# Scan sums, gatings, turns and evacuations placed elsewhere among the engines; wider weight slots; a matmul loop ahead of the first transposes

## The chip, the cores and the metric

The kernel runs on one core of one Trainium2 chip. The metric is the device time of one execution in microseconds (us). TensorE (PE) multiplies, VectorE (DVE), ScalarE (ACT) and GpSimd (POOL) do the element-wise work, SyncE (SP) issues most of the DMAs.

## The reference, cut to what matters

Two transformer blocks run one after the other on 512 tokens of width 1024, in float32. The parts that the change touches:

```
# block 1, token mixer: two scans over the sequence, each forward and backward
h_q, h_f_fwd, h_f_bwd, h_i, h_g, m_q, m_k, m_v, m_o, gates = split(rmsnorm(x) @ w_in + b_in)
o_h = hgrn2_scan(q, k_fwd, v, lf_fwd) + flip(hgrn2_scan(flip(q), ...))     # S_t = diag(f_t) S_{t-1} + k_t v_t^T
hgrn_out = head_rmsnorm(o_h) * silu(h_g)
qk = silu(dwconv(concat(m_q, m_k)))
h_m = mlstm_scan(q, k, v, ig, log_fg) + flip(mlstm_scan(flip ...))         # num / max(|den|, exp(-m))
mlstm_out = head_rmsnorm(h_m) * sigmoid(m_o)
x = x + concat(hgrn_out, mlstm_out) @ w_out
x = x + cross_attention(x, mem); x = x + squared_relu_mlp(x)
# block 2
proj = rmsnorm(h) @ w_in_2                       # windowed attention, gated linear attention, two gates
y_att = windowed_gqa(rope(q), rope(k), v) @ w_branch_attn
y_gla = (rmsnorm(gla(q, k, v, decay)) * silu(gr)) @ w_branch_gla
h = h + (sigmoid(g_att) * y_att + sigmoid(g_gla) * y_gla) @ w_out_2
h = h + expert_choice_ffn(rmsnorm(h))            # 16 experts, 64 tokens each
h = rmsnorm(h + sigmoid(rmsnorm(h) @ w_ple_gate) * (p @ w_ple))
```

## The kernel before, in words

Each engine has a hand-written instruction list; semaphores tie the lists together. PE's list sets the order of the program. What the change touches:

**Products and their weights.** A product `product_steps` takes a weight panel of 1024 x 512 in four parts. Each part is loaded raw by DMA into one of four raw slots, split into a high and a low half (by POOL alone with two instructions, L708 and L709, or by ACT for the high half, L718, and POOL for the low half, L727 and in the scan L987), and multiplied in three passes. One step is one bank's share of a part, 6 matmuls of 128x512. The split halves lie in two slots in `shared_r`, and for the panels in the list `wide` in two more in `spare_r`. A slot may be overwritten when PE has used the part that lay there. Where the moving operand is just being made (`ready`), PE waits ahead of a part for all the columns that the part needs.

**The start.** `first_pe` waits for the identity matrix and transposes the normed rows of x, 32 transposes of 128x128, token tile by token tile as DVE scales them (L431). ACT makes the high halves of the turned columns (L761), DVE the low halves (L767), and the first product follows.

**The scan (`hg_pe`, `hg_act`, `hg_pool`, `hg_dve`).** HGRN2 goes over four chunks of 128 tokens, u = 0 to 3, forward and backward at once. A chunk has seven levels. For a level POOL writes the exponents (four subtractions of 128x256, L1003 and L1007), ACT takes the exponential (L928), DVE multiplies the query in (`query`, L1039), PE makes the scores (L873), and DVE copies them under the level's mask (`pairs`, L1047), which frees the bank. The scan has four banks, used in turn. Between the levels stand a chunk's own pairs, the turned keys (L877), the outputs and the states (L894; DVE takes the states in, L1087 and L1089). The keys of the next chunk need two sums, `keys_sum` (L972). ACT makes the next chunk's exponentials with `keys_of` (L914) and DVE adds them in `key_both` (L1052). PE fills in steps of the mLSTM projection (`proj_m`), whose banks ACT empties in `hg_evacuate` (L903).

**The mLSTM (`mix_pe`, `mix_act`, `mix_dve`).** For each of four heads DVE fills the decay matrix (`near`), weighs the scores (`weigh`, L1411 and L1413), and makes four cells (L1435 to L1440), each of which ends with the release of its bank; the cells of a head use two banks in turn. In head 0 each cell is followed by the product of a tile of the HGRN output with its gate (L1444), in head 1 by the product with the reciprocal of its root mean square (L1449). Ahead of the cells of head 3 DVE takes in two columns of the turned HGRN output (L767).

**Block 2.** After the q, k, v projection `proj_a`, PE runs eight steps of `proj_g` and then turns the rotated queries and keys (L2505). `gla_pe` runs the linear attention between the steps of `proj_r`; `gla_turn` then turns its normed output in two halves (L2046), and ACT and DVE bring it in for the product `ygla`. ACT squares the outputs of the chunks (`gla_squares`, L1858) and empties the banks of `proj_r` (L1851 and L1943).

## Time and profile before

| | |
|---|---|
| median of 3 runs | 1871.67 us (1871.23 to 1877.39) |
| the profiled execution, its own time | 1871.47 us |
| its span, first to last instruction | 1869.7 us |
| busy: PE, DVE, ACT, POOL | 97%, 42%, 29%, 52% of the span |
| mean granted TensorE clock | 0.995 |
| DMA | 335.83 MB, mean 180 GB/s |

The time outside the span is 1.8 us. Busy times are averages over stages with different limits. "Idle before" in a row is the time that the engine stood still ahead of that instruction, and behind the arrow stands what ended it.

### The profile page before, as it was taken

The numbers are of one execution on the slowest core, as the hardware profiler recorded it, in microseconds if no ns is written. First come the engines' busy times: TensorE is split into PE (matmuls) and PEld (weight loads), VectorE is DVE, ScalarE is ACT, GpSimd is POOL, SyncE is SP. The second block draws the span as 40 slices with busy tenths as digits, with TensorE's granted clock in tenths as the row PEclk, the third lists the DMA queues.
The fourth block names the chain that finished last, engine by engine and source line by source line (L and its number), as shares of the span: only waits on it lengthen the run. The fifth ranks groups of instructions, "written<-read, shape, count | busy, mean of one in ns | idle before, by whom it ended". The sixth has DMA issues, their size and how long they took to land.

```text
span 1869.7 us, 22394 instructions
## 1 busy us (share of the span) xinstructions
PE 1817.9 (97%) x9105; PEld 1346.8 (72%) x9105; DVE 782.6 (42%) x1154; ACT 549.4 (29%) x1037; POOL 978.1 (52%) x547
## 2 busy tenths in 40 slices
PE   7998999999999999999999999999999999999998
PEld 6887888788888888888777888878744444433456
DVE  4375777734524301422676565433221222221234
ACT  5534557522422101211233444332230000000025
POOL 6499958467378878897565896437500000000022
PEclk9999999999999999999999999999999999999999
DMA  6231125223123222333322322114999999999991
GB/s 210 86 90 46 46 79 181 68 68 109 39 91 92 100 101 91 102 113 92 114 79 69 90 90 83 53 57 148 387 385 410 428 427 427 428 428 427 421 373 56
DMA packets 82918, 335.83 MB, mean 180 GB/s; under 512 B 6528, under 2 KB 8320, under 8 KB 67712
## 3 DMA queue, kind: packets, MB, share of 16 engines
q1 hardware_dynamic: 79296, 322.47, 46.1%
q10 hardware_dynamic: 3520, 11.93, 1.7%
q8 instruction: 73, 1.20, 0.3%
q14 instruction: 29, 0.24, 0.0%
HBM read 328.08 MB, written 6.29 MB: 179 GB/s over the span
## 4 chain that ended last, share of the span: by engine, by line
PE 80%; POOL 7%; DMA 5%; DVE 4%; ACT 2%; issue 1%; SPq 0%; ACTq 0%; DVEq 0%; POOLq 0%
PE bank L669 52%; PE bank L2168 13%; PE bank L2205 3%; DMA arena<-in_w_exp_up 3%; POOL arena L1007 2%; PE bank L2187 2%; DMA shared<-in_w_exp_up 2%; POOL arena L1003 2%; PE bank L690 1%; POOL shared_r L987 1%; PE bank L2322 1%; PE bank L1192 1%; PE bank L1829 1%; PE bank L1840 1%; PE bank L1206 1%
## 5 line engine op out<-in xcount | busy, mean ns | idle before, releaser
L669 PE MATMUL bank<-shared_r 128*128 128x512 f32 (+2 forms) x3036 | 699.0, 387 | 5.6 <-DVE shared_r L767 1.8
L669 PEld LDWEIGHTS bank<-shared_r 128*128 128x128 f32 x3036 | 554.2, 188 | 122.9 <-issue 9.3
L708 POOL TENSOR_TENSOR shared_r<-shared,small 128x1024 fp32r<-128x1024 f32 (+1 forms) x134 | 260.4, 1943 | 244.4 <-PE bank L669 243.8
L709 POOL TENSOR_TENSOR shared_r<-shared,shared_r 128x1024 fp32r<-128x1024 f32 (+1 forms) x134 | 327.2, 2442 | 10.5
L708 POOL TENSOR_TENSOR spare_r<-arena,small 128x1024 fp32r<-128x1024 f32 x2 | 3.8, 1892 | 468.5 <-DMA arena<-in_w_ple_gate 468.5
L2168 PE MATMUL bank<-arena 128*64 128x512 f32 x624 | 186.6, 596 | 0.8 <-ACT arena L2260 0.5
L2168 PE MATMUL bank<-shared,arena 128*64 128x512 f32 x592 | 181.4, 602 | 6.0 <-DMA shared<-in_w_exp_up 2.9
L669 PE MATMUL bank<-shared_r,arena_r 128*128 128x512 f32 x624 | 146.0, 393 | 0.0
L669 PEld LDWEIGHTS bank<-shared_r,arena_r 128*128 128x128 f32 x624 | 117.8, 190 | 24.2
L2168 PEld LDWEIGHTS bank<-shared,arena 128*64 128x64 f32 x592 | 58.6, 139 | 91.2 <-issue 91.2
L2168 PEld LDWEIGHTS bank<-arena 128*64 128x64 f32 x624 | 59.9, 138 | 56.8 <-issue 55.6
L2306 DVE TENSOR_TENSOR rows<-bank,rows 128x512 f32<-128x512 f32 x16 | 17.0, 1064 | 191.8 <-PE bank L2168 190.1
L669 PE MATMUL bank<-shared_r,spare_r 128*128 128x512 f32 (+1 forms) x408 | 88.9, 372 | 0.0
L669 PE MATMUL bank<-spare_r,shared_r 128*128 128x512 f32 (+1 forms) x372 | 84.2, 382 | 1.7 <-DVE shared_r L767 1.1
L2705 ACT ACTIVATE arena<-arena 128x512 f32<-128x512 f32 x32 | 20.2, 632 | 219.4 <-DVE arena L2934 219.0
L669 PEld LDWEIGHTS bank<-shared_r,spare_r 128*128 128x128 f32 x408 | 71.7, 189 | 13.2
L708 POOL TENSOR_TENSOR spare_r<-shared,small 128x1024 fp32r<-128x1024 f32 (+1 forms) x30 | 61.3, 2044 | 34.5 <-PE bank L669 34.3
L709 POOL TENSOR_TENSOR spare_r<-shared,spare_r 128x1024 fp32r<-128x1024 f32 (+1 forms) x30 | 77.1, 2569 | 2.4
L669 PEld LDWEIGHTS bank<-spare_r,shared_r 128*128 128x128 f32 x372 | 66.7, 188 | 15.0 <-issue 2.8
L669 PE MATMUL bank<-arena_r,shared_r 128*128 128x512 f32 x312 | 72.7, 391 | 2.1 <-ACT arena L1943 1.8
L544 DVE SCALAR_TENSOR_TENSOR X<-bank,small,X 128x512 f32<-128x512 f32 x16 | 12.0, 748 | 138.6 <-PE bank L669 138.6
L669 PEld LDWEIGHTS bank<-arena_r,shared_r 128*128 128x128 f32 x312 | 58.1, 188 | 14.3 <-issue 2.5
(483 smaller groups left out, 2600.8 us busy)
## 6 DMA issues: line engine op xcount, KB each, us to landing
shared<-in_w_in SPq DMA_DIRECT2D x80, 512.0 KB, 3.6
shared<-in_w_exp_up SPq DMA_DIRECT2D x11, 2048.0 KB, 25.5
arena<-in_w_exp_down SPq DMA_DIRECT2D x11, 2048.0 KB, 30.1
arena<-in_w_exp_gate SPq DMA_DIRECT2D x10, 2048.0 KB, 31.2
shared<-in_w_exp_gate SPq DMA_DIRECT2D x9, 2048.0 KB, 20.8
arena<-in_w_exp_up SPq DMA_DIRECT2D x9, 2048.0 KB, 23.7
shared<-in_w_up SPq DMA_DIRECT2D x32, 512.0 KB, 3.7
shared<-in_w_down SPq DMA_DIRECT2D x32, 512.0 KB, 3.6
```

What stands on the lines that cost most here:

```text
L669: ins = pe.matmul(dst, W_, x_, start=first, stop=final)
L690: ins = pe.matmul(bank[:, :], x[b][:, k, j * P:(j + 1) * P], halves[a][:, kk, :], start=k == 0 and (a, b) == (0, 0), stop=k == KT - 1 and ...
L708: link(pool.tensor_tensor(hi, raw(p), small[:, 18:19].to_broadcast([P, hi.shape[1]]), ALU.add))
L709: pool.tensor_tensor(lo, raw(p), hi.bitcast(F32), ALU.subtract).then_inc(S_("w_split"), 1)
L987: eng.tensor_tensor(lo, raw(first + i), hi.bitcast(F32), ALU.subtract).then_inc(S_("w_split"), 1)
L1003: pool.tensor_tensor(hg_half(q, b, 1 - d), one, two, ALU.subtract)
L1007: ins = pool.tensor_tensor(hg_half(k, b, d), one, two, ALU.subtract)
L1192: bank_ready(pe.matmul(bank[:, :], COUT[:, 4 + h, s * P:(s + 1) * P], COUT[:, h, :], start=True, stop=True), n)
L2168: ins = pe.matmul(banks_[h][x_rows(e), :], stay, panel[:, at, h * 512:(h + 1) * 512], start=k == 0, stop=k == KT - 1)
L2187: ins = pe.matmul(bank[:, :], OHT[i % 2][:, j * P:(j + 1) * P], YPS[b][:, h * 512:(h + 1) * 512], start=b == 0, stop=b == 1)
L2205: ins = pe.matmul(bank[:, dd * P:(dd + 1) * P], XS[:, j, d * P:(d + 1) * P], OH[:, j].rearrange("p e c -> p (e c)"), start=j == 0, stop=j ...
L2705: link(act.activation(HR[:, f % 4, :], HR[:, f % 4, :], ACT.Square))
```

## The change

It edits nine places. (1) `wide`: the panels of `proj_g` and `proj_v` get four split slots where they had two. (2) `first_pe`: 18 matmuls of the identity with itself, of 128x128, stand ahead of the first transposes; their results are not read. (3) `product_steps`: the wait for a column of the moving operand stands ahead of the first matmul that reads it, where it stood ahead of the part. (4) `hg_act`: at level 3 ACT empties the projection's banks ahead of `keys_of`. (5) `hg_pool` and `hg_dve`: the two `keys_sum` instructions of a chunk go from POOL at level 4 to DVE ahead of `key_both`; POOL waits for them at the last level; POOL makes at most one low half of a weight part per level. (6) `hg_dve`: the masked copy of level 3 stands ahead of `key_both` and `query` of level 5. (7) `mix_dve`: three of the four gate products go ahead of `near(0)`, the fourth behind the cells of head 0; the four products with the reciprocal go behind the cells of head 1; the two columns of the turned HGRN output are taken in behind the second cell of head 3. (8) `gla_act`: the last evacuation goes ahead of the squares of chunk 0. (9) PE: the first half of the linear attention's output is turned after 8 of the remaining 12 steps of `proj_r`, the second half after 5 steps of `ygla`; it was 12 and 8.

```
@@ -294,7 +294,7 @@
         else:
             eng.wait_ge(part_used, parts[p]["signal"])
 
-    wide = [p for a, b in (("proj_h", "proj_m"), ("down1", "proj_g"), ("gatt", "ygla")) for w in range(PB[a], PB[b]) for p in panels[w]["parts"]]
+    wide = [p for a, b in (("proj_h", "proj_m"), ("down1", "ygla")) for w in range(PB[a], PB[b]) for p in panels[w]["parts"]]
     between = [p for w in range(PB["xk"], PB["out1"]) for p in panels[w]["parts"]]
     scanned = [p for w in range(PB["proj_m"], PB["proj_m"] + 3) for p in panels[w]["parts"]][:11]
     split_at, slot_user, last_in = {}, {}, [None] * 4
@@ -436,6 +436,7 @@
     def first_pe(pe):
 
         pe.wait_ge(S_("ident"), 1)
+        keep_busy(pe, BASE["norm_mix"] + KT - 1, 18)
         for j in range(ST):
             pe.wait_ge(S_("first_xs"), j + 1)
             for d in range(KT):
@@ -645,17 +646,16 @@
                 pe.wait_ge(raw_full[p % 4], 16 * (p // 4 + 1))
                 halves = [raw(p).rearrange("p (k n) -> p k n", k=part["kp"])]
                 pairs = ((0, 0),)
-            for kk in range(part["kp"] if ready is not None else 0):
-                if isinstance(ready, Hidden):
-                    pe.wait_ge(S_("ht_lo"), ready.first + part["k0"] + kk + 1)
-                else:
-                    bank_done(pe, ready[part["k0"] + kk])
             for g in range(panel["groups"]):
                 n = panel["base"] + g
                 opens = p == panel["parts"][0] and panel["opens"]
                 bank = bank_claim(pe, n) if opens else banks[BANK[n]]
                 for kk in range(part["kp"]):
                     k = part["k0"] + kk
+                    if g == 0 and isinstance(ready, Hidden):
+                        pe.wait_ge(S_("ht_lo"), ready.first + k + 1)
+                    elif g == 0 and ready is not None:
+                        bank_done(pe, ready[k])
                     for a, b in pairs:
                         if fm:
                             W_, x_ = halves[a][:, kk, g * P:(g + 1) * P], x[b][:, k, 0:toks]
@@ -934,8 +934,6 @@
                     act.activation(HKD[1], HKD[1], ACT.Exp).then_inc(S_("h_kd"), 1)
                     for d in range(2):
                         act.activation(EG_[2 * (u % 2) + d], CH[:, d, :, chunk_of(d, u), C], ACT.Exp)
-                elif l == 3 and u < ST - 1:
-                    keys_of(u + 1)
                 elif l == 5 and u:
                     if u >= 2:
                         bank_written(act, hg_bank["out", 1, u - 1])
@@ -943,6 +941,8 @@
                     c = chunk_of(1, u)
                     towards_end(HQD[1], hg_view(CH, 1, c), 1, c).then_inc(S_("h_eqd"), 1)
                 hg_evacuate(act, done, hg_seen(g))
+                if l == 3 and u < ST - 1:
+                    keys_of(u + 1)
                 split_hi(act, "proj_m", hi, min(14, hg_parts(hg_seen(g))))
             for d in range(2 if u < ST - 1 else 0):
                 n = hg_bank["keys", d, u]
@@ -1006,16 +1006,13 @@
                     one, two = (key, ref) if d else (ref, key)
                     ins = pool.tensor_tensor(hg_half(k, b, d), one, two, ALU.subtract)
                 ins.then_inc(S_("h_d"), 1)
-                hg_split_lo(pool, False, lo, min(14, hg_parts(hg_seen(g - 1))) if g else 1)
+                hg_split_lo(pool, False, lo, min(14, lo[0] + 1, hg_parts(hg_seen(g - 1))) if g else 1)
                 if l == 0 and u < ST - 1:
                     if u:
                         bank_written(pool, hg_bank["keys", 1, u - 1])
                     c = chunk_of(1, u)
                     pool.tensor_tensor(HKD[1], hg_view(CH, 1, c), NLK[:, 1, :, c * C:(c + 1) * C], ALU.subtract).then_inc(S_("h_w"), 1)
-                if l == 4 and u < ST - 1:
-                    if u:
-                        pool.wait_ge(S_("h_kd"), 2 * u - 1)
-                    keys_sum(pool, u + 1)
+                if l == NL - 1 and u < ST - 1:
                     pool.wait_ge(S_("h_w"), 2 * u + 3)
         hg_split_lo(pool, False, lo, 14)
         bank_written(pool, BASE["proj_m"] + 8)
@@ -1114,12 +1111,16 @@
             pairs(u, 2)
             for d in range(2 if u else 0):
                 state(d, u - 1)
+            pairs(u, 3)
             if u == 1:
                 dve.tensor_copy(FG[0:64, :], GZ[64:128, :]).then_inc(S_("fg"), 1)
             if u < ST - 1:
+                if u:
+                    dve.wait_ge(S_("h_kd"), 2 * u - 1)
+                dve.wait_ge(S_("h_w"), 2 * u + 2)
+                keys_sum(dve, u + 1)
                 key_both(u + 1)
             query(u, 5)
-            pairs(u, 3)
             query(u, 6)
             pairs(u, 4)
             for d in range(2 if u else 0):
@@ -1389,6 +1390,10 @@
         conv_taps(dve, link, 1, (0, 1, 3, 4))
         scan_half = MIX[:, :, 0:512].rearrange("p c (h x) -> p c h x", h=H)
         dve.wait_ge(S_("cols"), 1)
+        for t in range(ST - 1):
+            if t == 2:
+                dve.wait_ge(S_("conv"), 5)
+            dve.tensor_tensor(MIX[:, t, 0:512], MIX[:, t, 0:512], GATE[:, t, 0:512], ALU.mult)
 
         def near(h):
 
@@ -1424,10 +1429,10 @@
             if h + 1 < H:
                 bank_done(dve, score(h, ST - 1))
                 near(h + 1)
-            if h == H - 1:
-                for d in range(2):
-                    evac_lo(dve, BASE["turn_a"] + d, XTS[:, 1, d, :], XTS[:, 0, d, :], mix_gain(d))
             for t in range(ST):
+                if h == H - 1 and t == 2:
+                    for d in range(2):
+                        evac_lo(dve, BASE["turn_a"] + d, XTS[:, 1, d, :], XTS[:, 0, d, :], mix_gain(d))
                 n = cell_out(h, t)
                 bank = bank_take(dve, n)
                 den = bank[:, :].rearrange("p (d x) -> p d x", d=2)[:, :, C]
@@ -1438,18 +1443,14 @@
                 o = MIX[:, t, 512 + h * P:512 + (h + 1) * P]
                 link(dve.tensor_scalar(o, bank[:, 0:C], sm_a[:, 0:1], None, ALU.mult))
                 release_own(dve, dve.scalar_tensor_tensor(o, bank[:, 256:256 + C], sm_a[:, 1:2], o, ALU.mult, ALU.add), n)
-                if h == 0:
-                    if t == ST - 1:
-                        dve.wait_ge(S_("scan_sq"), 1)
-                    ins = dve.tensor_tensor(MIX[:, t, 0:512], MIX[:, t, 0:512], GATE[:, t, 0:512], ALU.mult)
-                if h == 1:
-                    if t == 0:
-                        dve.wait_ge(S_("sd_part"), 2)
-                        link(dve.reciprocal(heads_of(head_r, 0), heads_of(head_ss, 0)))
+            if h == 0:
+                dve.wait_ge(S_("scan_sq"), 1)
+                link(dve.tensor_tensor(MIX[:, ST - 1, 0:512], MIX[:, ST - 1, 0:512], GATE[:, ST - 1, 0:512], ALU.mult))
+            if h == 1:
+                dve.wait_ge(S_("sd_part"), 2)
+                link(dve.reciprocal(heads_of(head_r, 0), heads_of(head_ss, 0)))
+                for t in range(ST):
                     ins = dve.tensor_tensor(scan_half[:, t], scan_half[:, t], heads_of(head_r, 0)[:, t].unsqueeze(2).to_broadcast([P, H, C]), ALU.mult)
-            if h == 0:
-                link(ins)
-            if h == 1:
                 ins.then_inc(S_("mix_a"), 1)
         for d in range(2, 4):
             evac_lo(dve, BASE["turn_a"] + d, XTS[:, 1, d, :], XTS[:, 0, d, :], mix_gain(d))
@@ -1928,9 +1929,9 @@
             if u == ST - 1:
                 link(gla_squares(act, 1))
                 link(gla_squares(act, 2))
-        link(gla_squares(act, 0))
         gla_evacuate(act, done, gla_first + gla_each * ST)
         assert done[0] == 12
+        link(gla_squares(act, 0))
         gla_squares(act, ST - 1).then_inc(S_("gla_sq"), 1)
         act.wait_ge(S_("gla_ms"), 1)
         act.activation(head_ss[:, 0:16], head_ss[:, 0:16], ACT.Sqrt).then_inc(S_("gla_sd"), 1)
@@ -2526,12 +2527,12 @@
         product(pe, PB["yatt"], [OTS[:, b] for b in range(2)], fm=True)
         steps = chain(*(product_steps(pe, PB["proj_r"] + i, XB, fm=i < 2) for i in range(4)))
         gla_pe(pe, steps)
-        run_steps(steps, 13)
+        run_steps(steps, 8)
         gla_turn(pe, 0)
         for _ in steps:
             pass
         steps = chain(*(product_steps(pe, PB["ygla"] + 2 * h + i, [GTS[:, b, 4 * h:4 * h + 4] for b in range(2)], fm=True, ready=eight("turn_gla")[4 * h:]) for h in range(2) for i in range(2)))
-        run_steps(steps, 8)
+        run_steps(steps, 5)
         gla_turn(pe, 1)
         for _ in steps:
             pass
```

VectorE in the scan, chunk 1, from the intake of the second states of chunk 0 to the first own pairs. Names: `bank_full` and `bank_free` are a bank's two semaphores, `h_e` counts ACT's exponentials, `h_ke` the next chunk's keys, `h_w` and `h_kd` what the sums need. Before:

```order
L1087 COPY arena<-bank 128x128 [waits bank_full1,bank_free0]
L1087 COPY arena<-bank 128x128 x3
L1118 COPY spare<-spare 64x512 [waits bank_free1]
L1052 TENSOR_TENSOR arena<-arena 128x512 [waits h_ke]
L1039 TENSOR_TENSOR arena<-arena 128x512 [waits h_e]
L1047 COPY_PREDICATED arena<-rows,bank 128x512 [waits bank_full3]
L1039 TENSOR_TENSOR arena<-arena 128x512 [waits h_e,bank_free3]
L1047 COPY_PREDICATED arena<-rows,bank 128x512 [waits bank_full2]
L1065 TENSOR_TENSOR rows<-arena,rows 128x512 [waits h_eqd,bank_free2]
L1065 TENSOR_TENSOR rows<-arena,rows 128x512 [waits h_eqd]
L1058 COPY_PREDICATED arena<-ident,bank 128x512 [waits bank_full2]
```

After the change:

```order
L1084 COPY arena<-bank 128x128 [waits bank_full1,bank_free0]
L1084 COPY arena<-bank 128x128 x3
L1044 COPY_PREDICATED arena<-rows,bank 128x512 [waits bank_full3,bank_free1]
L1116 COPY spare<-spare 64x512 [waits bank_free3]
L972 TENSOR_TENSOR arena<-arena 128x512 [waits h_w,h_kd]
L972 TENSOR_TENSOR arena<-arena 128x512
L1049 TENSOR_TENSOR arena<-arena 128x512 [waits h_ke]
L1036 TENSOR_TENSOR arena<-arena 128x512 [waits h_e] x2
L1044 COPY_PREDICATED arena<-rows,bank 128x512 [waits bank_full2]
L1062 TENSOR_TENSOR rows<-arena,rows 128x512 [waits h_eqd,bank_free2]
L1062 TENSOR_TENSOR rows<-arena,rows 128x512 [waits h_eqd]
L1055 COPY_PREDICATED arena<-ident,bank 128x512 [waits bank_full2]
```

The masked copy of level 3 (the first L1047 before, the first L1044 now) has moved up from behind `query` of level 5, the two sums L972 have come in ahead of `key_both`, and `query` of levels 5 and 6 (L1036 x2) now follow each other.

VectorE in the mLSTM, the first cell of head 0 and the head of the second. Before:

```order
L1435 SCALAR_TENSOR_TENSOR small<-bank,arena 128x2 [waits bank_full2]
L1436 TENSOR_TENSOR small<-bank,small 128x2 [waits dve_own]
L1437 RECIPROCAL small<-small 128x2 [waits dve_own]
L1439 TENSOR_SCALAR arena<-bank,small 128x128 [waits dve_own]
L1440 SCALAR_TENSOR_TENSOR arena<-bank,small,arena 128x128 [waits dve_own]
L1444 TENSOR_TENSOR arena<-arena 128x512 [waits bank_free2]
L1435 SCALAR_TENSOR_TENSOR small<-bank,arena 128x2 [waits bank_full3]
```

After the change, where the gate products now stand, behind the taps of the convolution and ahead of `near(0)` (L1405):

```order
L1251 SCALAR_TENSOR_TENSOR bank<-X,PT,bank 128x510 [waits bank_full3]
L1396 TENSOR_TENSOR arena<-arena 128x512 [waits dve_own,cols]
L1396 TENSOR_TENSOR arena<-arena 128x512
L1396 TENSOR_TENSOR arena<-arena 128x512 [waits conv]
L1405 SCALAR_TENSOR_TENSOR arena<-bank,arena,rows 128x128 [waits bank_full1,bank_full0]
```

Three of the four gate products have left the cells of head 0; the third waits for `conv`.

TensorE at the end of the linear attention, from the last steps of `proj_r` (`shared_r`, `spare_r`) to the product `ygla` (`arena_r,shared_r`). Before:

```order
L669 MATMUL bank<-shared_r 128x512 x12
L669 MATMUL bank<-spare_r,shared_r 128x512 x48
L669 MATMUL bank<-shared_r 128x512 x48
L2046 MATMUL bank<-ident,arena 128x128 x16
L669 MATMUL bank<-arena_r,shared_r 128x512 x48
L2046 MATMUL bank<-ident,arena 128x128 x16
L669 MATMUL bank<-arena_r,shared_r 128x512 x144
```

After the change:

```order
L669 MATMUL bank<-shared_r 128x512 x12
L669 MATMUL bank<-spare_r,shared_r 128x512 x48
L669 MATMUL bank<-shared_r 128x512 x24
L2047 MATMUL bank<-ident,arena 128x128 x16
L669 MATMUL bank<-shared_r 128x512 x24
L669 MATMUL bank<-arena_r,shared_r 128x512 x30
L2047 MATMUL bank<-ident,arena 128x128 x16
L669 MATMUL bank<-arena_r,shared_r 128x512 x162
```

The first turn has moved up by 24 matmuls of `proj_r`, the second by 18 matmuls of `ygla`.

## Rows read from the trace of the kernel before

**Rows 1.** Waits of PE, whole program: us in total, times, longest us.

```profile
PE bank L1206 <- DVE arena L1440: 1.8, 3, 0.9
```

**Rows 2.** The timeline of the start: start us, us, engine, line.

```profile
1.52 0.29 POOL L2361 TENSOR_SCALAR_AFFINE_SELECT ident<-ident 128x128 f32<-128x128 f32 x1 [0.23 <-POOL ident L2360]
...
10.68 0.75 DVE L431 TENSOR_SCALAR arena<-X,small 128x1024 f32<-128x1024 f32 x1
11.56 2.35 POOL L727 TENSOR_TENSOR shared_r<-shared,shared_r 128x1024 fp32r<-128x1024 f32 x1 [9.74 <-ACT shared_r L718]
...
15.79 11.15 PE L669 MATMUL bank<-shared_r 128*128 128x512 f32 x48 [1.81 <-DVE shared_r L767]
```

**Rows 3.** Window of the first transposes: us, PE and PEld busy (count), clock, DMA.

```profile
8.12:12.39 4.27, 4.27 (x20) 4.16 (x21) 1.00 1.05 398
```

**Rows 4.** Waits of PE in the scan, 121 to 262 us.

```profile
PE bank L877 <- DVE arena L1047: 4.2, 2, 3.0
PE bank L873 <- DVE arena L1047: 2.4, 1, 2.4
PE bank L873 <- DVE arena L1039: 2.0, 3, 1.4
PE bank L669 <- ACT X L903: 1.5, 1, 1.5
```

**Rows 5.** Windows: us, busy PE, PEld, DVE, ACT, POOL (count), granted clock, DMA.

```profile
121.50:242.30 120.80, 110.13 (x628) 94.13 (x627) 75.14 (x90) 62.95 (x96) 115.34 (x124) 0.97 0.17 49
...
156.00:160.00 4.00, 4.00 (x14) 3.34 (x14) 2.84 (x3) 3.09 (x4) 4.00 (x5) 0.58 0.00 0
```

**Rows 6.** The timeline of the scan, chunks 0 and 1.

```profile
153.91 1.36 DVE L1039 TENSOR_TENSOR arena<-arena 128x512 f32<-128x512 f32 x1 [5.15 <-ACT arena L928]
...
181.18 1.80 DVE L1087 COPY arena<-bank 128x128 f32<-128x128 f32 x8 [0.57 <-PE bank L894]
...
187.87 0.75 DVE L1047 COPY_PREDICATED arena<-rows,bank 128x512 f32<-128x512 int32 x1
...
188.68 1.09 PE L877 MATMUL bank<-ident,arena 128*128 128x128 f32 x8 [3.03 <-DVE arena L1047]
```

**Rows 7.** The lines of the sums and of `key_both`: ns min/median/max, first and last start.

```profile
L972 POOL TENSOR_TENSOR spare<-arena x4: 1091/1638/1756, 146.7 to 213.1; 128x512 f32<-128x512 f32 x4
L972 DVE TENSOR_TENSOR arena<-arena x2: 685/690/694, 114.4 to 115.0; 128x512 f32<-128x512 f32 x2
...
L1052 DVE TENSOR_TENSOR arena<-arena x4: 801/1276/2858, 129.7 to 218.2; 128x512 f32<-128x512 f32 x4
```

**Rows 8.** The timeline of the mLSTM: `near(0)`, and a gate product in head 0.

```profile
309.29 2.16 DVE L1400 SCALAR_TENSOR_TENSOR arena<-bank,arena,rows 128x128 f32<-128x128 f32 x8 [7.08 <-PE bank L1160]
...
327.26 1.54 DVE L1444 TENSOR_TENSOR arena<-arena 128x512 f32<-128x512 f32 x1
```

**Rows 9.** The timeline around `proj_g`.

```profile
933.93 11.15 PE L669 MATMUL bank<-shared_r 128*128 128x512 f32 x48 [1.33 <-POOL shared_r L709]
...
945.62 2.84 PE L2505 MATMUL bank<-ident,arena 128*128 128x128 f32 x24 [0.53 <-DVE arena L2975]
```

**Rows 10.** The timeline at the end of the linear attention.

```profile
1229.15 11.16 PE L669 MATMUL bank<-spare_r,shared_r 128*128 128x512 f32 x48 [0.57 <-ACT rows L1851]
...
1236.91 3.26 DVE L2034 SCALAR_TENSOR_TENSOR arena<-arena,rows 128x256 f32<-128x256 f32 x8 [3.04 <-ACT rows L1937]
...
1251.03 1.91 PE L2046 MATMUL bank<-ident,arena 128*128 128x128 f32 x16
...
1254.72 11.17 PE L669 MATMUL bank<-arena_r,shared_r 128*128 128x512 f32 x48 [1.78 <-ACT arena L1943]
...
1267.98 17.25 PE L669 MATMUL bank<-arena_r,shared_r 128*128 128x512 f32 x75 [0.35 <-DVE arena_r L767]
```

**Rows 11.** Windows in the expert stage, and SyncE's issue of its first large loads.

```profile
1440.00:1500.00 60.00, 60.00 (x316) 27.34 (x314) 12.39 (x18) 6.73 (x8) 0.00 (x0) 1.00 1.01 428
...
1316.69 0.94 SPq L2144 DMA_DIRECT2D arena<-in_w_exp_gate  x2
```

63 lines of the change are left out of this document (32 added, 31 removed).

## The prediction

> **What bounds the kernel.** I read the busy shares first. PE is busy for 97% of the span, so the change can only win where PE waits, or where it runs at the low clock. The list of PE's waits, cut by stage, then says what ended each wait. The edits touch five stages. In the mLSTM PE waits three times, 1.8 us in all, for the cells' release [rows 1]. At the start the first product begins at 15.79, 1.81 us after the transposes [rows 2]. In the scan four kinds of wait make 4.2 + 2.4 + 2.0 + 1.5 = 10.1 us [rows 4]; three end with DVE, one with ACT. The windows add the clock: over the scan the mean granted clock is 0.97, and in 156 to 160 it is 0.58, the low level (1.2 GHz) for most of that stretch, right behind a wait of 2.4 us [rows 5]. At the full level those 120.8 us would lose about 0.03 x 120.8 = 3.6 us less. At the entrance to block 2's attention PE waits 1.33 and 0.53 [rows 9], at the end of the linear attention 0.57, 1.78 and 0.35 [rows 10]. By waits and clock the changed parts hold at most 1.8 + 1.8 + 10.1 + 3.6 + 1.9 + 2.7 = 21.9.
>
> **The start, edits 2 and 3.** The first 20 transposes take 4.27 us, 213 ns each [rows 3]; turns of the same shape later take 1.91 / 16 = 119 ns [rows 10]. The records grant 1.00 in this window, so the granted clock doesn't explain the 213 ns; what the engine did before does differ, for it stood idle. The last scaling ends at 10.68 + 0.75 = 11.43 [rows 2]. If the 18 matmuls bring the 119 ns, the last eight transposes end at 11.43 + 0.95 = 12.4 and not at 13.98 (15.79 - 1.81). POOL's first weight part ends at 11.56 + 2.35 = 13.91 [rows 2] and is the next limit: the product starts at about 14.0, 1.8 earlier. If the loop changes nothing, the wait per column still lets the first matmuls start one column sooner, about 0.7 (estimate: 1.81 is ACT's high half and two low halves of DVE). The loop costs 18 x 213 ns = 3.8 us, 7.7 if each takes two passes, from 1.52 + 0.29 = 1.81 on; it ends by 9.5, and the work behind it is limited by 11.43. Value **-1.8**, from 0 to -1.8.
>
> **The scan, edits 4 to 6.** POOL loses six instructions of `keys_sum`, three turns of two, 1.1 to 1.76 us each with a median of 1.64 over four of them [rows 7], about 9 us. POOL is busy 115.34 of 120.8 us, PE 110.13 [rows 5]; without the sums POOL has 106, so POOL's total stops being the limit. DVE takes six at 0.69 [rows 7] = 4.1 us, on an engine busy 75.1 of 120.8.
> Chunk 0: the two sums stand on POOL ahead of level 5's exponents; DVE's `query` of level 5 starts at 153.91 after 5.15 idle, waiting for ACT's exponential [rows 6]. Behind it comes the copy that frees PE's bank, the wait of 2.4 [rows 4]. POOL reaches level 5 about 2 x 1.64 = 3.3 sooner. What is late next is DVE's low half of a weight part, one instruction, so I take the 2.4, and 1.1 of the low clock's loss behind it (4 us at 0.58 cost 1.7): -3.5.
> Chunk 1: the states are in at 181.18 + 1.80 = 182.98, but the level-3 copy stands behind `key_both` and a `query` that waits, and comes at 187.87; PE's 3.03 ends with it [rows 6]. It now comes at 183.0, so the wait goes whole, and most of the low clock behind it. Behind the copy (0.75) stand the small copy L1118 (half as many partitions, 0.5 as an estimate), 2 x 0.69 of sums and a median `key_both` of 1.28 [rows 7]: 183.0 + 0.75 + 0.5 + 1.4 + 1.3 = 186.9, against 187.87 - 1.36 (the length of the other `query` of level 5) = 186.5 for the `query` before. Even. With ACT's evacuation ahead of `keys_of` (1.5 [rows 4]; `keys_of` stands ahead of it, I count 1.0): -4.0 and -1.0.
> Chunk 2: the wait of 4.2 - 3.03 = 1.17 could go as in chunk 1, but the sums come in its path; I count -0.3 over chunks 2 and 3. The wait that POOL gains, for the sums at the last level, holds up the next chunk's exponents behind it; the sums are done by 186.9, two levels before, so it costs nothing unless they stretch.
> Against this, one low half per level is put off to the later levels, which gives POOL's splits less slack ahead of `proj_m`: +1.3, half of one split (2.4 to 2.8). Sum -3.5 - 5.0 - 0.3 + 1.3 = **-7.5**. Bounds: -13.7 if all waits and the clock go, 0 if the sums on DVE take what POOL gives.
> The price of a sum on DVE is the weak point. DVE's `key_both`, of the same shape and engine, took 801, 1276 and up to 2858 ns [rows 7]: 2.86 is the one that ran beside a POOL split. I take 0.7 to 1.3, since the median is there. The Trainium skill ("SBUF — State Buffer", section "Who interferes with whom") says that a DVE instruction with two SBUF inputs contends with a GpSimd instruction that reads SBUF, and that the loser is blocked for the whole instruction. The 2858 ns agree with it; by the rule at every sum this is the slower rival below.
>
> **The mLSTM, edit 7.** A gate product takes 1.54 us [rows 8] and stands between the release of one cell and the next cell; PE's waits there are the 1.8 of [rows 1]. Three of them move ahead of `near(0)`, where DVE stands idle for 7.08 us [rows 8]; 3 x 1.54 = 4.6 fit, and that cover also hides them unless `conv` comes within the last 1.5 us of it. The fourth, and the products with the reciprocal, go behind the last cell, so no release waits for them; what is queued behind them is the next head's `weigh`, and a part of a product's length can come back there. The waits in heads 0 and 1 go, 1.5 of the 1.8, and I add 0.8, half a gate product, for score products that start sooner. Value **-2.3**, from -1.2 to -3.3.
>
> **The entrance, edit 1.** With four slots, the split of the first part of `proj_g` need not wait for the old part's last use, so POOL's L709 is done ahead of 933.93: 1.33 goes. The 0.53 behind it waits for DVE's rotation [rows 9], which POOL's splits then disturb less; I count 0.4. Value **-1.7**, from 0 to -1.9.
>
> **The linear attention, edits 8 and 9.** The squares of chunk 0 come later behind the evacuation, and 4.8 us of slack cover them (next sentences). The first half is normed at 1236.91 + 3.26 = 1240.2 [rows 10]; its turn, at 1251.03, moves up by 24 matmuls of 11.16 / 48 = 0.23 us, to about 1245.0, and still has 4.8 us in hand. ACT's evacuation ahead of the squares takes away 0.57; the turned columns reach ACT and DVE 5.4 sooner, so that 1.78 and 0.35 go. Value **-2.7**, from -2.0 to -2.8.
>
> **Sum.** -1.8 - 7.5 - 2.3 - 1.7 - 2.7 = -16.0. The profiled execution spans 1869.7 and has 1.8 outside it, 1871.5, which is 0.2 below the median shown: span 1853.7, time **1855.5**. A difference below 0.3%, 5.6 us, can't be told from no change here.
>
> **Rivals.**
> *The scan keeps its pace* (chance 0.25). POOL still opens every level, and the chain from POOL's exponents over ACT and DVE to PE is as long as before; only local waits go. For it: POOL is the busiest engine [rows 5]. Against it: the two longest waits have DVE's order as cause. Scan -4 to 0: 1859.0 to 1863.0.
> *The scan gains all* (0.05): -11 to -13.7, 1849.3 to 1852.
> *Given back downstream* (0.10). The expert stage is bound by its loads: DMA share 1.01 at 428 GB/s [rows 11]. Its first large load is issued at 1316.69 on SP [rows 11], in a fixed order behind others; if that start didn't come earlier, all that is won ahead of it would be waited off there: 1868 to 1871.5. Against it: these issues wait for slots that PE frees, so they move with PE.
> *Slower* (0.05). The two sums, `key_both` and the `query` behind them each wait for a POOL split and take 2.86 as the worst `key_both` did [rows 7]. Chunk 0: 2 x 2.86 and 1.6 more for `key_both` are 7.3, less the idle 5.15, +2.2. Chunk 1: `query` ends at 183.0 + 0.75 + 0.5 + 3 x 2.86 + 1.36 = 194.2 and not at 187.87, +6.3, less the 3.0 won, +3.3. Chunk 2 as chunk 1, less 1.17, +5.1. The `query` at 2.86 and not 1.36 adds 1.5 to each: together 10.6 + 4.5 = +15.1 in place of -7.5, less 8.5 from the other stages, 1878. The twelve instructions cost 1.2 us for each 0.1 us, so it passes the time before from 2.86 - 6.6 / 12 = 2.3 us an instruction on. Against it stand the median of 1.28 and the lowest 0.80 of `key_both` [rows 7]: not each of them met a split. The Trainium skill's rule on the two engines ("SBUF — State Buffer", "Who interferes with whom") would give this rival if it held at every instruction.
>
> **Chances and range.** Forecast, 1851 to 1861: 0.55; slow scan 0.25, full gain 0.05, given back 0.10, slower 0.05. Faster by over 0.3% are the first three, 0.85. The range 1849 to 1865 leaves out the last two, 0.15; its ends are the unknown prices of the scan and the start.
>
> **What would show it.** Right: the first transposes at about 119 ns, the first product at about 14.0; no waits of 3.0 and 2.4 for the masked copies (L1044 now), and a granted clock of 1.00 through the scan; DVE's L972 below 1.4 us; no wait on the cells in heads 0 and 1; `proj_g` without a wait on POOL; `ygla` without a wait on ACT. Wrong: transposes still at 213 ns; L972 near 2.8 us; PE's waits for exponentials or POOL's splits grown by what the others lost; a new wait for loads after 1316.

## The result and the profile after

The changed kernel takes 1888.27 us (median of 4 runs, 1887.57 to 1890.77), the kernel before 1873.57 in the same comparison: a ratio of 1.0079, with a 95% interval of 1.0057 to 1.0101. It is slower by 14.7 us; 1855.5 was predicted, with 1849 to 1865 as the range. The profiled execution spans 1885.8 us (before 1869.7).

PE's list of waits after the change (us in total, times, longest us), the rows that answer to [rows 1] and [rows 4] and the new ones:

```profile
PE bank L2506 <- DVE arena L2976: 9.9, 1, 9.9
PE bank L1193 <- DVE arena L1418: 7.1, 2, 6.8
PE bank L873 <- DVE arena L1036: 5.3, 3, 2.8
PE bank L2047 <- DVE arena L2035: 4.2, 1, 4.2
...
PE bank L868 <- DVE arena L1044: 3.4, 1, 3.4
...
PE bank L1207 <- DVE arena L1445: 0.3, 1, 0.3
```

The waits at the cells have shrunk from 1.8 to 0.3. Three waits, all ended by DVE, have grown: to 9.9 from 0.5 [rows 9], to 6.8 (of the 7.1) from 0.3 (the list of before has one of 0.3 for the same product), and to 4.2 where before had no row. In the scan PE's waits add up to 9.6 (the 5.3 and 3.4, and two of 0.6 and 0.3 that the cut leaves out) in place of the 10.1 of [rows 4] and one of 0.4 beside them; the mean granted clock over the stretch of [rows 5], 121.5 to 242.3, is 0.97 again.

Where they count is seen from the start of the same matmul in both profiles (us from the span's start, and the difference to before; the last two columns are kernels of the experiments):

| the first or last matmul of | before | after | all_held | keys_held_copy_cols |
|---|---|---|---|---|
| first product, first | 15.79 | -1.40 | -0.87 | -1.77 |
| scan, own pairs of chunk 0 | 133.02 | -1.33 | -0.84 | -1.70 |
| scan, states, last | 247.56 | -3.11 | -1.03 | -5.11 |
| mLSTM, first `near` | 308.53 | -3.09 | -1.00 | -5.11 |
| mLSTM, cells, last | 373.07 | +4.08 | -3.27 | -7.39 |
| cross attention, first turn of the probabilities | 477.02 | +5.12 | -2.18 | -7.39 |
| windowed attention, scores, first | 949.60 | +15.09 | -4.40 | -8.03 |
| linear attention, last | 1225.46 | +15.05 | -4.47 | -8.09 |
| router, first | 1347.84 | +17.37 | -6.97 | -10.59 |
| last matmul of all | 1861.15 | +16.11 | -8.03 | -9.59 |

Read downwards, the change has won 1.4 at the start and 1.8 in the scan, lost 7.2 in the mLSTM (-3.09 to +4.08), 1.0 behind its cells, 10.0 ahead of the windowed attention and 2.3 at the end of the linear attention. The three grown waits lie in the three large losses. Behind each of them the granted clock is at or near its low level (1.2 GHz): 0.50 in 351.11 to 354.89, 0.50 in 958.58 to 960.34, 0.58 in 1278.17 to 1281.48. Each has the same picture. The mLSTM, timeline of DVE, POOL and PE (start us, us), and ahead of it the row of the same four products before (ns min/median/max, first and last start us):

```profile
L1449 DVE TENSOR_TENSOR arena<-arena,rows x4: 693/716/1451, 340.4 to 346.3; 128x512 f32<-128x512 f32 x4
```

```profile
339.98 1.89 POOL L708 TENSOR_TENSOR spare_r<-shared,small 128x1024 fp32r<-128x1024 f32 x1 [3.84 <-PE bank L669]
...
340.21 10.05 DVE L1453 TENSOR_TENSOR arena<-arena,rows 128x512 f32<-128x512 f32 x4
...
341.95 2.71 POOL L709 TENSOR_TENSOR spare_r<-shared,spare_r 128x1024 fp32r<-128x1024 f32 x1
...
344.63 2.34 POOL L708 TENSOR_TENSOR shared_r<-shared,small 128x1024 fp32r<-128x1024 f32 x1
347.04 2.67 POOL L709 TENSOR_TENSOR shared_r<-shared,shared_r 128x1024 fp32r<-128x1024 f32 x1
...
351.11 3.78 PE L1193 MATMUL bank<-arena 128*128 128x512 f32 x4 [6.81 <-DVE arena L1418]
```

In the second list L1453 is the four products with the reciprocal, now in a row behind the cells of head 1: 10.05 us for four, where before one took 0.69 to 1.45. The four instructions of two of POOL's splits stand beside them almost without a gap, and three of these are also a little longer than the usual 2.39 or 1.89. The scores of head 2 wait 6.81 for DVE, and their four matmuls then take 3.78 where other heads' take 1.88. The rotation, ahead of the windowed attention:

```profile
941.32 2.08 POOL L708 TENSOR_TENSOR shared_r<-shared,small 128x1024 fp32r<-128x1024 f32 x1
941.57 2.11 DVE L2970 TENSOR_TENSOR arena<-arena,rows 128x256 f32<-128x256 f32 x1
943.48 2.46 POOL L709 TENSOR_TENSOR shared_r<-shared,shared_r 128x1024 fp32r<-128x1024 f32 x1
943.61 2.61 DVE L2971 TENSOR_TENSOR arena<-arena,rows 128x256 f32<-128x256 f32 x1
946.08 2.39 POOL L2410 TENSOR_TENSOR arena_r<-arena,arena_r 32x1024 fp32r<-32x1024 f32 x1
946.25 2.50 DVE L2972 TENSOR_TENSOR arena<-arena 128x256 f32<-128x256 f32 x1
...
958.58 1.76 PE L2506 MATMUL bank<-ident,arena 128*128 128x128 f32 x7 [9.93 <-DVE arena L2976]
```

DVE's rotation instructions begin 0.13 to 0.25 us behind a POOL instruction and end just after it, one for one: 2.11, 2.61, 2.50. Eight of the twelve stand so after the change (1.93 to 2.61). Four did so before too (1.87 to 2.61), one of them here:

```profile
936.11 2.61 DVE L2969 TENSOR_TENSOR arena<-arena,rows 128x256 f32<-128x256 f32 x1
```

PE's turn waits 9.93, and its first seven matmuls then take 251 ns each (1.76 / 7), against 118 in [rows 9]: the engine had stood idle, and the granted clock is 0.50 in that stretch, where before it was 1.00. The mean of the whole span is 0.991 where it was 0.995. The end of the linear attention:

```profile
1267.30 1.89 POOL L708 TENSOR_TENSOR shared_r<-shared,small 128x1024 fp32r<-128x1024 f32 x1 [2.82 <-PE bank L669]
1267.86 10.25 DVE L2035 SCALAR_TENSOR_TENSOR arena<-arena,rows 128x256 f32<-128x256 f32 x8 [3.98 <-ACTq L1946]
...
1272.74 2.21 POOL L708 TENSOR_TENSOR shared_r<-shared,small 128x1024 fp32r<-128x1024 f32 x1 [1.01 <-PE bank L669]
...
1278.17 3.31 PE L2047 MATMUL bank<-ident,arena 128*128 128x128 f32 x16 [4.21 <-DVE arena L2035]
```

Eight products of 128x256 take 10.25 us, 3.26 before (the first half in [rows 10]; the second half's are as short), and the second turn waits 4.21. In the scan the two sums on DVE, by the tile that they write (ns min/median/max; the first row also holds the two at 113 that make the keys of chunk 0):

```profile
L972 DVE TENSOR_TENSOR arena<-arena x4: 687/964/1350, 113.1 to 183.5; 128x512 f32<-128x512 f32 x4
L972 DVE TENSOR_TENSOR spare<-arena x4: 692/1130/2876, 147.4 to 216.7; 128x512 f32<-128x512 f32 x4
```

and one of the places where that is paid, chunk 1:

```profile
184.71 2.38 POOL L987 TENSOR_TENSOR shared_r<-shared,shared_r 128x1024 fp32r<-128x1024 f32 x1 [0.40 <-ACT shared_r L718]
184.78 2.86 DVE L1049 TENSOR_TENSOR arena<-arena 128x512 f32<-128x512 f32 x1
...
188.81 1.41 PE L873 MATMUL bank<-arena 128*128 128x128 f32 x5 [2.78 <-DVE arena L1036]
```

`key_both` begins 0.07 behind a split, takes 2.86, and PE waits 2.78 for the `query` behind it. At the start the transposes now run at the rate of the later turns:

```profile
10.21 2.84 PE L444 MATMUL bank<-ident,arena 128*128 128x128 f32 x24 [0.38 <-DVE arena L431]
...
11.99 2.35 POOL L727 TENSOR_TENSOR shared_r<-shared,shared_r 128x1024 fp32r<-128x1024 f32 x1 [10.17 <-ACT shared_r L718]
...
14.39 1.90 PE L669 MATMUL bank<-shared_r 128*128 128x512 f32 x7 [1.35 <-POOL shared_r L727]
```

They take 2.84 / 24 = 118 ns, and the first product waits for POOL's first weight part (11.99 + 2.35 = 14.34). No run takes the loop out alone, so that the rate is the loop's doing is not shown apart.

### The profile page after: what moved, and what is told of

The parts are those of the page before. It is cut to its first block, busy times and chain, and to the rows that moved or that the text cites. A ratio compares the mean times of both kernels' runs of the same rounds, so it can differ in the third digit from the quotient of the medians.

```text
span 1885.8 us, 22449 instructions
## 1 busy us (share of the span) xinstructions
PE 1825.9 (97%) x9141; PEld 1356.0 (72%) x9141; DVE 814.1 (43%) x1160; ACT 551.1 (29%) x1037; POOL 971.6 (52%) x541
## 4 chain that ended last, share of the span: by engine, by line
PE 81%; DVE 6%; DMA 5%; POOL 4%; ACT 2%; issue 1%; SPq 0%; ACTq 0%; DVEq 0%; POOLq 0%
PE bank L669 52%; PE bank L2169 13%; PE bank L2206 3%; DMA arena<-in_w_exp_up 3%; PE bank L2188 2%; DMA shared<-in_w_exp_up 2%; PE bank L690 1%; POOL arena L1003 1%; POOL arena L1007 1%; PE bank L873 1%; PE bank L1207 1%; PE bank L2323 1%; PE bank L1193 1%; POOL shared_r L727 1%; PE bank L1841 1%
## 5 line engine op out<-in xcount | busy, mean ns | idle before, releaser
L669 PE MATMUL bank<-shared_r 128*128 128x512 f32 (+2 forms) x2844 | 655.3, 387 | 2.6 <-POOL shared_r L727 1.6
L669 PEld LDWEIGHTS bank<-shared_r 128*128 128x128 f32 x2844 | 520.2, 189 | 112.4 <-issue 6.7
L708 POOL TENSOR_TENSOR shared_r<-shared,small 128x1024 fp32r<-128x1024 f32 (+1 forms) x126 | 243.8, 1935 | 243.7 <-PE bank L669 243.2
L709 POOL TENSOR_TENSOR shared_r<-shared,shared_r 128x1024 fp32r<-128x1024 f32 (+1 forms) x126 | 308.2, 2446 | 9.9
L669 PE MATMUL bank<-shared_r,spare_r 128*128 128x512 f32 (+1 forms) x504 | 111.6, 376 | 0.0
L669 PE MATMUL bank<-spare_r,shared_r 128*128 128x512 f32 (+1 forms) x468 | 107.8, 385 | 0.3 <-DVE shared_r L767 0.3
L669 PEld LDWEIGHTS bank<-shared_r,spare_r 128*128 128x128 f32 x504 | 89.5, 188 | 17.1 <-issue 0.3
L709 POOL TENSOR_TENSOR spare_r<-shared,spare_r 128x1024 fp32r<-128x1024 f32 (+1 forms) x38 | 95.9, 2524 | 3.0
L669 PEld LDWEIGHTS bank<-spare_r,shared_r 128*128 128x128 f32 x468 | 84.3, 188 | 17.7 <-issue 1.9
L2935 DVE TENSOR_SCALAR arena<-bank 128x512 f32<-128x512 f32 x32 | 21.9, 684 | 106.8 <-PE bank L669 106.5
```

The source lines that it names most:

```text
L669: ins = pe.matmul(dst, W_, x_, start=first, stop=final)
L708: link(pool.tensor_tensor(hi, raw(p), small[:, 18:19].to_broadcast([P, hi.shape[1]]), ALU.add))
L709: pool.tensor_tensor(lo, raw(p), hi.bitcast(F32), ALU.subtract).then_inc(S_("w_split"), 1)
L2935: bank_release(dve.tensor_scalar(HR[:, f % 4, :], bank[:, :], 0.0, None, ALU.max), n)
```

## Experiments

All are edits of the kernel after the change, and "less" and "more" are against its median of 1888.27 us. The kernel before, run beside them, had medians of 1873.99 us (the first four), 1876.49 (the next four) and 1875.21 (the last three); ratios are to it. It was 1873.57 beside the kernel after the change, so 2 or 3 us between two groups can stand there without any edit. To hold a split means that POOL waits ahead of it for a semaphore of DVE. The code is cut to the lines that matter, some of them shortened, and line numbers shift by a few from kernel to kernel.

**hold_mix.** GpSimd waits ahead of the last part of `xv`.

```
-        split_parts_of(pool, link, "xv", skip=1)
+        split_parts_of(pool, link, "xv", skip=1, hold=(7, "mix_a", 1))   # part 7 waits for mix_a
```

> Two theories. Turn-taking: a VectorE instruction with two inputs in SBUF and a weight split on GpSimd never run at the same time; where both stand in a row they alternate, so VectorE's row takes one split for each of its instructions. Place: the rows are late because of where they stand, behind work that PE doesn't wait for, and they last as long whatever GpSimd does. This kernel leaves VectorE's order as the change made it and lets GpSimd begin the last split of `xv` only when the four products with the reciprocal are done. Turn-taking: the four products take about 3 us in place of 10.05, PE's wait of 6.8 us at the scores of head 2 falls below 0.5, the time falls by 6 to 7 us to about 1881.5. Place: the products take 10 us still and the time stays at 1888, or a little above, since a split comes later.

Measured: 1882.07 us, 6.2 less; ratio to before 1.0045 (1.003 to 1.006).

```profile
342.38 2.50 DVE L1455 TENSOR_TENSOR arena<-arena,rows 128x512 f32<-128x512 f32 x4
...
344.96 1.89 POOL L710 TENSOR_TENSOR spare_r<-shared,small 128x1024 fp32r<-128x1024 f32 x1 [6.64 <-DVE arena L1455]
```

The same four instructions at the same place in DVE's order take 2.50 us, and POOL waits 6.64 for them. PE's wait of 6.8 is gone. Nothing but a split was moved, so the place in the order was not the cause.

**hold_rope.** GpSimd waits ahead of the third part of `proj_g`; the wide slots stay.

```
-        split_parts_of(pool, link, "proj_g", count=4)
+        split_parts_of(pool, link, "proj_g", count=4, hold=(2, "roped", 1))
```

> The wide slots stay as the change made them; GpSimd begins the third part of `proj_g` only when VectorE has rotated the queries and keys. Turn-taking: the twelve rotation instructions and the copies, 20 us long after the change, take about 6 us (0.6 each for the large, 0.2 for the small), PE's wait of 9.9 us goes with the 2 us of low clock behind it, and the time falls by 10 to 12 us to about 1877. Place (or the wide slots themselves): the wait stays, 1888 or more, since two splits come later.

Measured: 1878.22 us, 10.0 less; ratio 1.002 (1.001 to 1.003).

```profile
941.63 0.42 DVE L2971 TENSOR_TENSOR arena<-arena,rows 128x256 f32<-128x256 f32 x1
...
945.45 1.89 POOL L710 TENSOR_TENSOR shared_r<-shared,small 128x1024 fp32r<-128x1024 f32 x1 [5.67 <-DVE arena L2978]
...
951.30 2.79 PE L2508 MATMUL bank<-ident,arena 128*128 128x128 f32 x24
```

A rotation instruction takes 0.42 us, and the turn begins without a wait, behind the eight steps of `proj_g`. Between the cross attention and the windowed attention of the table, this profile wins 2.3 us over the kernel before, where the profile after the change loses 10.0.

**two_slots.** The old list of wide panels is back.

```
+    wide = [... ("proj_h", "proj_m"), ("down1", "proj_g"), ("gatt", "ygla") ...]
```

> The panels of `proj_g` to `proj_v` have two split slots again; all else is as after the change. Turn-taking: GpSimd waits for PE between its splits, VectorE gets its turns, the wait of 9.9 us goes, and the waits of 1.3 and 0.5 us of the kernel before come back: the time falls by 8 to 10 us to about 1879, some 2 us above the kernel with the held split. Place: no more than 2 us to gain.

Measured: 1880.86 us, 7.4 less; ratio 1.004 (1.0025 to 1.0055).

```profile
941.74 11.15 PE L669 MATMUL bank<-shared_r 128*128 128x512 f32 x48 [1.33 <-POOL shared_r L709]
...
953.43 2.84 PE L2506 MATMUL bank<-ident,arena 128*128 128x128 f32 x24 [0.53 <-DVE arena L2976]
```

The two waits of [rows 9] are back to the hundredth, 1.33 and 0.53, and nothing larger; the stretch of the table in which the wide slots lose 10.0 comes out even with before. The 7.4 are a little less than the 8 to 10 us expected. With two slots POOL stands still there for 1.35 and 1.08 us until PE frees one, and DVE runs seven instructions in that time; with four slots POOL's gaps are 0.14 at most.

**recip_back.** The four products behind one cell each, as before the change.

```
+                if h == 1:
+                    ins = dve.tensor_tensor(scan_half[:, t], ..., ALU.mult)      # behind cell t
```

> The four products with the reciprocal stand behind the four cells of head 1 one by one again; all else is as after the change. Turn-taking: between the cells VectorE reads PSUM or short operands, so the four products meet one or two splits and not four: PE's 6.8 us go, up to 0.9 us at the cells come back, the time falls by about 6 us to 1882. Place: VectorE's work ahead of the scores of head 2 is the same in either order, so the wait stays within 1 us of 6.8 and the time at 1887 to 1888.

Measured: 1882.81 us, 5.5 less; ratio 1.0048 (1.0033 to 1.0063). The last two of the four products:

```profile
339.36 0.69 DVE L1450 TENSOR_TENSOR arena<-arena,rows 128x512 f32<-128x512 f32 x1
...
341.32 1.46 DVE L1450 TENSOR_TENSOR arena<-arena,rows 128x512 f32<-128x512 f32 x1
```

Spread out, three of them ran with no split beside them or only the end of one (0.69 to 0.73) and one met one (1.46). The waits at the cells are 1.2 us again, 0.9 more than after the change.

**gla_hold.** GpSimd waits ahead of the second part of `ygla`.

```
-        rest("ygla", 0)
+        rest("ygla", 0, hold=(1, "gla_o", 2))
```

> As after the change, but GpSimd begins the second part of `ygla` only when VectorE has normed the second half of the linear attention's output. Turn-taking: the eight products of that half take 3.3 us as before the change, in place of 10.25; PE's wait of 4.2 us for them goes, and as PE needs that part for the last six matmuls ahead of the turn, about 3 us of it come back as a wait for GpSimd: the second turn comes 1 to 2 us sooner than after the change. Place: the eight products stay near 10 us, and the turn comes later by the split.

Measured once: 1886.87 us, so only the profile counts here.

```profile
1266.79 3.26 DVE L2037 SCALAR_TENSOR_TENSOR arena<-arena,rows 128x256 f32<-128x256 f32 x8 [3.98 <-ACTq L1948]
1270.12 1.90 POOL L710 TENSOR_TENSOR shared_r<-shared,small 128x1024 fp32r<-128x1024 f32 x1 [6.72 <-DVE arena L2037]
...
1274.49 1.77 PE L669 MATMUL bank<-arena_r,shared_r 128*128 128x512 f32 x6 [2.97 <-POOL shared_r L711]
```

The products take 3.26, as before the change. The wait changes its owner: 2.97 for POOL's part. The turn begins at 1276.06 and not 1278.17; 1.07 of that is an earlier start of the stage, so 1.0 is won, at the lower end of what was expected.

**sums_pool.** The sums of the keys are back on GpSimd.

```
-                keys_sum(dve, u + 1)
+                if l == 4 and u < ST - 1: keys_sum(pool, u + 1)
```

> As after the change, but the two sums of a chunk go back to GpSimd at level 4; the level-3 copy, the evacuation and the one low half per level stay moved. After the change the sums took 2.2 to 3.5 us a pair on VectorE and PE waited 2.8 and 1.7 us for the `query` behind them in chunks 1 and 2. If the move has won what the prediction counted for chunk 0, the end of the scan comes 2 to 4 us later than after the change, 1890 to 1892. If VectorE pays for it by turn-taking, the waits only change sides: the end of the scan stays within 1 us, and the time at 1887 to 1889.

Measured: 1893.08 us, 4.8 more; ratio 1.0094 (1.0075 to 1.0114), whose interval overlaps that of the change itself (1.0057 to 1.0101), so the times alone don't show a difference. In the profile the last product of the states starts 2.2 us later than after the change (246.60 against 244.44), of which 0.4 was there ahead of the scan.

The first theory holds at best at its lower end: moving the sums to DVE was worth about 2 us of one profile, in spite of the splits.

**all_held.** Three holds and the second turn after 8 steps of `ygla`.

```
+                if g == 1: pool.wait_ge(S_("h_k"), 1)         # ahead of POOL's low half, level 1 of chunk 0
     hold=(7, "mix_a", 1), hold=(2, "roped", 1) as above
-        run_steps(steps, 5)
+        run_steps(steps, 8)                                    # ahead of gla_turn(pe, 1)
```

> As after the change, with GpSimd's splits held behind VectorE's row at three places (the products with the reciprocal, the rotation, and the first `key_both` of the scan, which took 2.9 us in the profile after the change and 7.6 us in that of the kernel with two slots held), and the second half of the linear attention turned after 8 steps of `ygla` as before the change (the first half stays at 8 steps of `proj_r`). Turn-taking: minus 6.2 and minus 10 as each measured alone, minus 4 at the linear attention, minus up to 4 at the scan's begin in those executions that lose there: about 1867, and faster than the kernel before by 5 to 7 us. Place: what was gained alone comes back at a later wait; 1872 or more.

Measured: 1864.14 us (1863.47 to 1865.10), ratio 0.9941 (0.9925 to 0.9956): faster than both kernels. The third hold came out of hold_rope's profile, where the first `key_both` of the scan met more than one instruction of POOL:

```profile
128.63 2.41 POOL L989 TENSOR_TENSOR shared_r<-shared,shared_r 128x1024 fp32r<-128x1024 f32 x1
128.69 7.59 DVE L1051 TENSOR_TENSOR arena<-arena 128x512 f32<-128x512 f32 x1 [4.12 <-ACT arena L916]
...
131.00 1.24 POOL L1005 TENSOR_TENSOR arena<-arena 128x256 f32<-128x256 f32 x2
...
132.20 1.24 POOL L1009 TENSOR_TENSOR arena<-arena 128x256 f32<-128x256 f32 x2
133.40 2.34 POOL L989 TENSOR_TENSOR arena_r<-shared,arena_r 128x1024 fp32r<-128x1024 f32 x1
...
136.43 1.26 PE L870 MATMUL bank<-arena 128*128 128x128 f32 x8 [4.27 <-DVE arena L1051]
```

DVE's one instruction lasted 7.59 us, from 128.69 until just after six instructions of POOL had ended at 135.74, and PE waited 4.27. hold_mix and two_slots show the same, 7.60; the profile after the change shows 2.86 at that place, and that of before 2.86 too. With the hold:

```profile
128.87 0.69 DVE L1053 TENSOR_TENSOR arena<-arena 128x512 f32<-128x512 f32 x1 [4.12 <-ACT arena L916]
```

**all_held_old_scan.** All of all_held, with edits 4 to 6 undone.

> As the kernel with all splits held, but with the scan of the kernel before (evacuation, sums, low halves and the level-3 copy at their old places; the held first `key_both` stays). By the prediction's walk of the scan this costs 7.5 us: about 1874. By the profile after the change, where the scan won 1.7 us, it costs 1 to 2: about 1869.

Measured: 1865.78 us, ratio 0.9948 (0.9933 to 0.9964). The scan's edits are worth 1.6 us there, not 7.5; the spreads (1863.47 to 1865.10, 1864.71 to 1866.93) overlap by 0.4.

**keys_held.** All of all_held, and in the scan GpSimd waits for `key_both` at the last level of chunks 0 to 2 too.

```
-                if g == 1:
-                    pool.wait_ge(S_("h_k"), 1)
+                if g == 1 or (l == NL - 1 and u < ST - 1):
+                    pool.wait_ge(S_("h_k"), 1 if g == 1 else u + 2)
```

> As the kernel with all splits held, and in the scan GpSimd begins the split at the last level of chunks 0 to 2 only when VectorE has made `key_both`. In the kernel with all splits held `key_both` took 2.9 us beside such a split in chunk 1 and the sums 3.5 us in chunk 2, and PE waited 2.8 and 1.65 us for the `query` behind them. Turn-taking: `key_both` takes 0.7 us and the sums under 2.6 a pair, the two waits shrink by about 2 and 1.5 us: 1861. If the scan is paced by GpSimd (the rival of the prediction that the scan keeps its pace), its split comes later and the time stays at 1864 or rises.

Measured: 1862.72 us (1860.81 to 1864.28), ratio 0.9935 (0.9923 to 0.9947). `key_both` (L1053) with all splits held, and here:

```profile
L1053 DVE TENSOR_TENSOR arena<-arena x4: 677/896/2860, 128.9 to 221.6; 128x512 f32<-128x512 f32 x4
```

```profile
L1053 DVE TENSOR_TENSOR arena<-arena x4: 679/688/1096, 127.5 to 215.2; 128x512 f32<-128x512 f32 x4
```

It takes 0.7 in the median, 1.1 at most. The scan from own pairs to the last state wins 3.0 in the profile (-2.24 to -5.19), 0.2 in all_held. The medians differ by 1.4, which isn't clear of noise: their spreads of 1.6 and 3.5 us overlap, and so do the intervals of the ratios. What is shown is `key_both` and the profile's scan, where the mean granted clock is 1.00 (all_held 0.96).

**keys_held_copy.** All of keys_held, with one line of DVE's order moved.

```
             query(u, 5)
+            pairs(u, 4)
             query(u, 6)
-            pairs(u, 4)
```

> As keys_held, and the masked copy of level 4 stands ahead of the `query` of level 6. In chunk 0 PE waits 3.4 us for that copy, which stands behind a `query` that waits for ACT and behind a low half that VectorE makes itself (1.64 us). If VectorE's order is the cause, most of this wait goes and the time falls by 2 to 3 us more, to about 1858.5. If GpSimd's exponents pace the chunk, the wait reappears at the scores of the next level and the time stays at keys_held's.

Measured: 1861.21 us, ratio 0.9925 (0.9913 to 0.9937); 1.5 less than keys_held, not 2.5, with spreads that overlap, and in the profiles the scan wins less than there (2.4 against 3.0). The 3.4 us at the copy are gone from chunk 0, and 2.0 stand 5 us later:

```profile
161.47 1.12 DVE L1040 TENSOR_TENSOR arena<-arena 128x512 f32<-128x512 f32 x1 [2.76 <-ACT arena L930]
...
162.73 2.05 PE L875 MATMUL bank<-arena 128*128 128x128 f32 x8 [2.02 <-DVE arena L1040]
```

It is a wait for a `query`, which itself had waited 2.76 for ACT's exponential, so for the chain of exponents: the second theory has most of it.

**keys_held_copy_cols.** All of keys_held_copy, with the two columns back ahead of head 3's cells.

> As keys_held_copy, and the two turned columns of the HGRN output are taken in ahead of the cells of head 3 as before the change. After the change the sixteen products of the mLSTM's output with its gate took 8.2 us and not 4.3, beside a split, and the stage lost 1.0 us behind the cells. Turn-taking: the row stands ahead of that split again, 4.3 us, and 1 us is won, about 1857.5. Otherwise no change beyond 0.3.

Measured: 1860.33 us (1859.45 to 1861.90), ratio 0.9921 (0.9909 to 0.9933): the lowest median here, within the spread of keys_held_copy. The sixteen products of the mLSTM's output, after the change and here:

```profile
L1464 DVE SCALAR_TENSOR_TENSOR arena<-arena,rows x16: 339/340/2552, 382.0 to 389.8; 128x128 f32<-128x128 f32 x16
```

```profile
L1468 DVE SCALAR_TENSOR_TENSOR arena<-arena,rows x16: 346/346/352, 369.4 to 373.3; 128x128 f32<-128x128 f32 x16
```

```profile
371.57 3.85 POOL L710 TENSOR_TENSOR shared_r<-shared,small 128x1024 fp32r<-128x1024 f32 x1 [17.59 <-PE bank L669]
```

Two of sixteen met a split after the change and lasted as long as it (2025 and 2552 ns). Here a split met the row too, at 371.57, but it came while a product was running, and it was the split that stood: 3.85 us and not 1.89, while the other products kept their 0.35. The kernel before shows the same at that place, 3.85 at 378.96. The matmuls of the cross attention start 1.7 us earlier than in keys_held_copy (-5.71 and -7.39), of which 0.6 is the execution's earlier offset in the scan. That leaves the 1 us expected; the medians differ by 0.9, within their spreads.

## Why the prediction was wrong

**The start.** Right: -1.4 and not -1.8; the rate of the transposes and the next limit, POOL's first part, were as said. That part came 0.4 later. The twelve kernels with this start have -0.9 to -2.3 in their profiles.

**The scan.** Mis-sized: -7.5 predicted, -1.8 in the profile, 1.6 between all_held and all_held_old_scan. The prediction's walk took each wait away where it stood and asked only DVE's order what came next. PE's waits there fell by 0.9 in all and the mean granted clock stayed at 0.97, so the clock's share of the term (1.1 in chunk 0, about 1 in chunk 1) was not won either. The 3.03 of chunk 1 did go, and 2.78 came back at the `query` behind the sums and `key_both`, since these took 2.51 and 2.86 and not the 1.4 and 1.3 of the walk; of the 2.4 of chunk 0, 3.4 stand at the next copy. With the splits held there too, the scan wins 2.4 to 3.4 in the three last profiles. What is left fits the rival that the scan keeps its pace, 0 to 4: keys_held_copy shows a removed wait coming back at the next exponents.

**The mLSTM.** The step that failed: "what is queued behind them is the next head's `weigh`, and a part of a product's length can come back there". The sentence saw the place and priced it at a part of 1.54; the four in a row took 10.05, and `weigh` waited for all. For the change without the contest the term was right: in all_held the stage wins 2.27 (-1.00 to -3.27), -2.3 was predicted. The 1.0 behind the cells was missed too: with the two columns moved, costed at nothing, the sixteen products come later, and two of them wait for a split that before waited for them.

**The entrance.** The step that failed: DVE's rotation, "which POOL's splits then disturb less". It is the reverse: a slot that need not be waited for lets POOL run through, and eight of the twelve rotation instructions, not four, then last as long as one of POOL's. That price could be read before the change: the trace that the prediction took its 0.53 from has 2.61 for such an instruction. +10.0 in place of -1.7. With the splits held the term is -2.2 (-2.18 to -4.40). The last two kernels show -0.6 in that stretch (-7.39 to -8.03 in the table), since 1.7 is lost ahead of `proj_g`, where their granted clock falls to 0.71 and 0.65 (888 to 892; all_held has 1.00); from there on they win 2.4 like the others.

**The linear attention.** The first half was walked, the second was not: its eight products were taken as 3.26 us, because they stood alone before. The earlier turn put PE's need at 1273.96 (1278.17 - 4.21) while the products, beside two splits, ended at 1278.11. +2.3 in place of -2.7; with the turn after 8 steps -2.5 (-4.47 to -6.97).

So three terms of five were right for a kernel in which POOL keeps away (and which leaves the second turn of the linear attention at its old place), and wrong in sign for this one. The mechanism of the slower rival was the right one; it was looked for at the sums of the scan, the only instructions that change engine, and given one chance in twenty. The three rows that lost most stayed on DVE, and only their neighbours changed. The Trainium skill's rule ("SBUF — State Buffer", "Who interferes with whom") names no engine change as its condition: a DVE instruction with two SBUF inputs contends with a GpSimd instruction that reads SBUF, and the one that comes second is blocked. The traces here agree: beside a split 0.42 us became 2.1 to 2.6, 0.69 became 2.2 to 2.9, and hold_mix and hold_rope gave both back by moving the splits alone.

What stays open: why the first `key_both` waited for one POOL instruction in some profiles (2.86 to 2.92 in five kernels) and for six in others (7.6 in three). How far behind the split it began doesn't decide it: 0.10 us after the change, but 0.05 and 0.06 in sums_pool and gla_hold, which show 2.92, and 0.06 to 0.07 in the three with 7.6. The gain at the router also shrinks by the end in some kernels (-11.33 to -10.65 in keys_held, -10.59 to -9.59 in the last), in the stage that waits for loads [rows 11]; that was not followed up.
